# Subtracting the low parts of the experts' down tiles on GpSimd instead of VectorE

## The edit

The low parts of the 128 down tiles are made by GpSimd (`v_low`), the first two before the row of `c` and the first three modulation tiles are loaded. The refills of the modulation ring and the row fetches are then issued between the low parts, two or three tiles after the tile whose product and add free their slots.

```diff
+            def v_low(n):
+                p = FRONT + n
+                g.wait_ge(w_hi, p + 1)
+                nc.gpsimd.tensor_tensor(wp[:, p % 2, 1, :], ring.raw[:, p % R, :], wp[:, p % 2, 0, :].bitcast(F32),
+                                        ALU.subtract).then_inc(v_lo, 1)
+
             for c in range(BEFORE, BEFORE + LEAD):
                 fetch_down(c)
+            v_low(0)
+            v_low(1)
             g.wait_ge(slab_out[2], 16 * TT)
             g.wait_ge(slab_out[3], 16 * TT)
             g.dma_start(M.rows[:, 0, :], d["c_rows"][2].partition_broadcast(P)).then_inc(M.rows_in, 16)
@@
             M.start_mul(g, nc.gpsimd)
 
-            for i in range(M.tiles - MG):
-                g.wait_ge(M.multiplied, i + 1)
-                g.dma_start(M.ring[:, i % MG, :], d["w_mod"][i + 48 + MG]).then_inc(M.ready[i % MG], 16)
-                if BEFORE + LEAD + i < CALLS:
-                    fetch_down(BEFORE + LEAD + i)
+            i = 0
+            for n in range(2, V_TILES + 2):
+                if n < V_TILES:
+                    v_low(n)
+                if n % 4 != 1 and n > 3:
+                    if i < M.tiles - MG:
+                        g.wait_ge(M.multiplied, i + 1)
+                        g.dma_start(M.ring[:, i % MG, :], d["w_mod"][i + 48 + MG]).then_inc(M.ready[i % MG], 16)
+                    if BEFORE + LEAD + i < CALLS:
+                        fetch_down(BEFORE + LEAD + i)
+                    i += 1
+            assert i >= M.tiles - MG
@@
-            def low(n):
-                p = FRONT + n
-                dve.wait_ge(w_hi, p + 1)
-                V.tensor_tensor(wp[:, p % 2, 1, :], ring.raw[:, p % R, :], wp[:, p % 2, 0, :].bitcast(F32), ALU.subtract).then_inc(v_lo, 1)
-
             weigh(0)
             weigh(1)
-            low(0)
             act_low(0)
             act_low(1)
-            low(1)
             m = 0
             for n in range(2, V_TILES):
                 weigh(n)
-                low(n)
                 act_low(n)
                 if n % 4 and m < M.tiles:
                     M.dot(dve, m)
```

## What the kernel has to compute

```python
def peer(h, wq, k1, k2, u, v):
    ...  # per token and head: the 16 best experts and their softmax gates
    def expert_block(args):
        xb, eb, gb = args
        act = jax.nn.gelu(jnp.einsum("pd,ped->pe", xb, jnp.take(u, eb, axis=0)), approximate=False)
        return jnp.einsum("pe,ped->pd", (gb * act).astype(v.dtype), jnp.take(v, eb, axis=0))
...
x = x + mod[5] * peer(modulate(rmsnorm(x, norm_ffn_g[l]), mod[3], mod[4]), *peer_w)
```

## Baseline

| what | value |
|---|---|
| profiled execution | 3709.89 us, span 3707.9 us |
| down tiles: first and last low part start | 1893.4 and 2464.4 us |
| TensorE busy in 2000 to 2100 us | 97.03 us, granted clock 1.00 |
| VectorE busy in 2000 to 2100 us | 84.43 us |
| GpSimd busy in 2000 to 2100 us | 29.99 us |
| DMA share and rate in 2000 to 2100 us | 1.05, 379 GB/s |
| low part of a down tile on VectorE | 1220 ns, x128 |
| in the down part, VectorE alone: gating, activations' low part, modulation product, its accumulator read, row add | 570, 552, 1219, 83, 1281 ns |

### One profiled run, no edit

How to read it: one execution, slowest core, us unless ns; L and a number is a source line. 1 busy time by engine, 2 the same in 40 slices (tenths; PEclk the granted TensorE clock), 3 DMA queues, 4 the chain that set the end, 5 groups by cost and what they waited for, 6 DMA issues and landing times. The chain is left out here.

```text
span 3707.9 us, 46749 instructions
## 1 busy us (share of the span) xinstructions
PE 3422.5 (92%) x17940; PEld 3005.4 (81%) x17940; DVE 2415.1 (65%) x4052; ACT 1508.0 (41%) x2046; POOL 1163.8 (31%) x797
## 2 busy tenths in 40 slices
PE   7999999979989999689979999989899998699998
PEld 6888877768889999679979999977688887678886
DVE  6655544444557999668858888876564576756354
ACT  5555555445343333345523333345442234434222
POOL 1222222127137888444432332320110024320002
PEclk9999999989999999889989999999999999899999
DMA  5111111036338889556699999961223222222331
GB/s 186 55 52 52 37 52 46 29 113 218 130 93 273 304 305 315 193 217 226 248 359 381 380 379 380 379 240 32 63 92 102 93 90 55 50 87 91 97 97 63
DMA packets 263277, 616.56 MB, mean 166 GB/s; under 512 B 93424, under 2 KB 135664, under 8 KB 260880
## 3 DMA queue, kind: packets, MB, share of 16 engines
q1 hardware_dynamic: 203968, 383.72, 31.6%
q0 software_dynamic: 55584, 202.40, 14.6%
q10 hardware_dynamic: 3504, 27.46, 1.9%
HBM read 556.08 MB, written 52.43 MB: 164 GB/s over the span
## 5 line engine op out<-in xcount | busy, mean ns | idle before, releaser
L1398 PE MATMUL peer_banks<-peer_h_parts,peer_w_parts 128*128 128x384 f32 (+1 forms) x3456 | 650.9, 346 | 25.7 <-POOL peer_w_parts L1688 20.4
L1398 PEld LDWEIGHTS peer_banks<-peer_h_parts,peer_w_parts 128*128 128x128 f32 x3456 | 609.4, 190 | 53.1 <-POOL peer_w_parts L1688 31.4
L1398 PE MATMUL peer_banks<-peer_act_parts,peer_w_parts 128*128 128x384 f32 x3072 | 559.9, 340 | 39.2 <-DVE peer_act_parts L2116 38.6
L1398 PEld LDWEIGHTS peer_banks<-peer_act_parts,peer_w_parts 128*128 128x128 f32 x3072 | 536.5, 190 | 60.8 <-DVE peer_w_parts L2121 43.1
L1398 PE MATMUL ffn_ps<-h_parts,ffn_w_parts 128*128 128x512 f32 x1920 | 441.4, 392 | 18.2 <-DVE h_parts L2734 11.0
L1398 PEld LDWEIGHTS ffn_ps<-h_parts,ffn_w_parts 128*128 128x128 f32 x1920 | 363.2, 189 | 95.1 <-DVE ffn_w_parts L2572 15.7
L1398 PE MATMUL ffn_ps<-ffn_hidden,ffn_w_parts 128*128 128x512 f32 x1920 | 438.1, 390 | 1.5 <-DVE ffn_hidden L2641 1.5
L1688 POOL TENSOR_TENSOR peer_w_parts<-slots,peer_w_parts 128x1024 fp32r<-128x1024 f32 x142 | 351.9, 2479 | 274.8 <-ACT peer_w_parts L1851 272.6
L1398 PEld LDWEIGHTS ffn_ps<-ffn_hidden,ffn_w_parts 128*128 128x128 f32 x1920 | 360.4, 188 | 77.7 <-issue 3.1
L1851 ACT ACTIVATE peer_w_parts<-slots 128x1024 fp32r<-128x1024 f32 x272 | 287.5, 1057 | 208.9 <-PE peer_banks L1398 191.1
L2418 ACT ACTIVATE ffn_w_parts<-slots 128x1024 fp32r<-128x1024 f32 x160 | 168.6, 1057 | 310.8 <-PE ffn_ps L1398 303.5
(11 more groups left out here) (585 smaller groups left out, 5853.0 us busy)
## 6 DMA issues: line engine op xcount, KB each, us to landing
slots<-in_peer_u SPq DMA_DIRECT2D x128, 512.0 KB, 4.2
slots<-in_peer_v SPq DMA_DIRECT2D x128, 512.0 KB, 12.5
slots<-in_mlp_w SPq DMA_DIRECT2D x128, 512.0 KB, 3.5
peer_slab<-in_w_mod POOLq DMA_DIRECT2D x96, 512.0 KB, 7.2
peer_acts<-h SPq DMA_DIRECT2D x128, 192.0 KB, 5.1
peer_gates<-peer_slab ACTq DMA_DIRECT2D x16, 1536.0 KB, 13.5
peer_slab<-peer_acts SPq DMA_DIRECT2D x128, 192.0 KB, 11.8
peer_slab<-peer_gates SPq DMA_DIRECT2D x128, 192.0 KB, 11.2
```

The lines of the kernel that those rows point to most:

```text
L1398: last = nc.tensor.matmul(out, w(a, k), x(b, k), start=start and k == ks[0] and n == 0, stop=stop and k == ks[-1] and n == 2)
```

## Measured

The edit cost 2.8% of the run time.

The changed kernel takes 3814.11 us, median of 4 runs (3810.55 to 3816.15), beside 3709.97 us before; the ratio is 1.0279, 95% interval [1.0266, 1.0292]: 104 us slower. The profiled execution has a span of 3808.6 us.

A forecast was written before the change was run, and what follows sets the result against it. The prediction took the transfers to bound the down part; late loads about +9 us, the start +3.4, the first tile 1 us earlier and the end saving 1 at most summed to +10 to +13: 3720 us, range 3708 to 3740.

The forecast's parts named there:

- the 17.1 that the prediction added up: Experts' down part: VectorE works about 4.9 us on three tiles of four and 2.3 on the fourth, against 18.0 of pace.
- GpSimd's budget: Down part: GpSimd's four low parts of 2.48 us plus issues and gaps take about 17.1 us per four tiles, under 18.0.
- The 2.48 us that the prediction took for a subtract: Down part: the time of each low part on GpSimd, counted four times per four tiles.
- the transfers set the pace: Down part: transfers at 378 GB/s start a tile every 4.5 us, so taking 1.22 us per tile off VectorE wins nothing.
- The late modulation loads: Down part: one load in three, issued one tile before its product, stalls TensorE up to 1.8 us per four tiles; +9 us.
- landings would get shorter: Down part: as the queue empties, loads land sooner than 7.2 us, so only 0.3 us per four tiles was taken.
- The start: Start of the down part: c's row, issued behind the second low part, delays the sigmoid and makes tile 2 late: +3.4 us.
- the first down tile came earlier: Start of the down part: the first tile starts 1 us earlier.
- slower to be likeliest, at 0.59: Whole kernel: chance 0.59 of slower, beside 0.32 for within and 0.09 for faster by over 0.2%.

## Review

### Why the prediction was wrong

**The main cause.** In the changed kernel GpSimd's subtract reads SBUF while VectorE runs operations with two inputs in SBUF, and the two don't run side by side: the second waits until the first is done. Per four tiles VectorE has 3 x (0.55 + 0.55 + 1.22 + 0.08 + 1.28) + 1.1 = 12.1 us left and GpSimd 4 x 2.36 = 9.4 us, together 21.5; the measured pace was 4 x 5.31 = 21.2 us, beside 18.0 before, and over 32 groups of four that is about 104 us. The cause was shown from two sides. With the low parts on VectorE and the changed order of loads the kernel took 3709.49 us; a subtract of dead tiles on GpSimd beside it, for which nobody waited, made that 3905.32. And with the subtraction in the changed kernel replaced by fills of the same length that read nothing (2.35 us, same place, same signals; the low parts then stay at zero) it took 3740.34 us instead of 3814.11, and 3706.73 with the modulation loads issued one place earlier as well.

The sum of 21.5 us is an estimate and somewhat high, since the records of neighbouring operations overlap by some 0.1 us. By its busy share VectorE has 11.3 us per four tiles (249.63 us of 400 in the kernel with the fills and the earlier loads), which makes 20.7 with GpSimd's 9.4. Before the change it had 15.4 (342.23 of 400), not the 17.1 that the prediction added up. With the subtracts of dead tiles that makes 24.8, and four tiles took 24.3 us there.

The Trainium skill, "SBUF — State Buffer", "Who interferes with whom", says it: a VectorE instruction with two SBUF inputs contends with a GpSimd instruction that reads SBUF, not with one that only writes it. The traces agree: beside the subtracts the row add reached 3414 ns, beside the fills 1284 ns, and the add whose accumulator lay in PSUM took 1.29 us while it shared 0.8 us with a subtract.

**The step that failed** was GpSimd's budget: "about 17.1 per four tiles ... fits under 18.0". The number is fair, but it treated the two engines as independent. It added GpSimd's operations to its own issues, and never VectorE's to GpSimd's: 11.3 and 9.4 us together are above 18.0. The trace of the kernel before had the warning, in the start of the down part (its timeline: start us, duration us), where GpSimd has one such operation:

```profile
1897.83 2.37 POOL L166 TENSOR_TENSOR peer_slab<-peer_slab 128x1024 f32<-128x1024 f32 x1 [17.12 <-ACT peer_slab L162]
1898.16 2.45 DVE L2111 TENSOR_TENSOR peer_slab<-peer_slab 128x384 f32<-128x384 f32 x1 [1.46 <-DMA peer_slab<-peer_acts]
```

The gating product, 0.55 us in the other tiles, takes 2.45 us and ends 0.41 us after GpSimd's operation, at 1900.61 beside 1900.20. That is 1.9 us for one meeting, and the 128 subtracts that the change brought lengthened VectorE's operations by 238 us in all, 1.9 each. VectorE was relieved of 128 x 1.22 = 156 us. That leaves it 82 us more, and it now also waits 83.5 us for ScalarE's high parts of the activations, where it waited for none before.

The part ahead of it, where GpSimd makes the low parts of the up tiles, showed the same many times. There VectorE has an operation with two inputs in SBUF, in the kernel before (min/median/max in ns):

```profile
L2079 DVE TENSOR_TENSOR h<-peer_iota,peer_selt x48: 1206/1222/3276, 1499.9 to 1836.2; 128x1024 f32<-128x1024 f32 x48
```

Its mean was 1708 ns. The one at 1608.85 us took 2.76 and ended 1.08 us after the subtract that ran from 1608.13 to 1610.53. The 2.48 us that the prediction took for a subtract is a mean from that part, with such waits in it; alone a subtract takes 2.36.

**That the transfers set the pace, so that relief of VectorE wins nothing, was right.** With writes in place of the subtraction and the earlier loads, VectorE was busy 250 us of 400 instead of 342, the transfers moved 380 GB/s as before, and the ratio to before was 0.9999 [0.9990, 1.0009].

**The late modulation loads** were forecast at about +9 us. The mechanism exists and was undersized, and in the changed kernel it was hidden. With fills in place of the subtraction, VectorE waited 101.3 us for these tiles, and the kernel lost 28 us by the ratios (1.0075 with the late loads, 0.9999 with the earlier ones), 34 by the medians, which are of two sets of runs: about 1 us per four tiles. In the changed kernel the slower pace gave the loads time. The latest third was issued 6.6 us before its product and landings took 6.5; VectorE waited 2.1 us in all, and issuing every load one place earlier gave a ratio of 1.0267 [1.0250, 1.0284] beside 1.0279 [1.0266, 1.0292]. The prediction had at most 1.3 us per four tiles (19.3 against 18.0) and took 0.3, because landings would get shorter. That was a guess: with the fills they stayed at 7.2 us.

**The start** was forecast at +3.4 us, because the row of c is loaded only behind the second low part. The order did change: ScalarE's sigmoid started at 1902.46 instead of 1896.68, and TensorE idled 7.2 us before the third tile. But the kernel with the fills and the earlier loads has the same order at the start. TensorE idled 5.9 us there before the third tile, and its ratio to before was 0.9999 [0.9990, 1.0009]: the start shows no cost in the time. Part of the reason may be that the first down tile came earlier, in the changed kernel at 1890.63 us beside 1895.20, where the prediction gave it 1 us. That the transfers, which set the pace, win back the rest during the wait fits this too; no run shows it by itself.

**The range** of 3708 to 3740 us failed with the first step alone: none of its terms could reach 104 us. That the prediction held slower to be likeliest, at 0.59, came true by luck: it gave the late loads and the start as reasons, and neither cost anything that could be measured in the changed kernel.

### What to carry to other kernels

Before moving work from VectorE to GpSimd, sort the operations of both by where their inputs lie: GpSimd operations that read SBUF and VectorE operations with two SBUF inputs must be added in one budget, and the move costs time as soon as that sum exceeds the pace that something else sets. Here 1.22 us left VectorE per tile and 2.36 us came to the common budget, which rose from 15.4 to 20.7 us per four tiles, against a pace of 18.0. Look in the trace before for any place where the two already meet, and compare that operation's maximum and mean with its median; and after freeing an engine, ask whether the next wait (here, for loads issued one or two tiles ahead) was only hidden by the first.

### What the runs showed of the hardware

- VectorE and GpSimd shut each other out for whole instructions, but for some 0.1 us, and in both directions: VectorE's product of 0.55 us took 2.75 us behind a subtract, and GpSimd's subtract of 2.36 us up to 3.36 us behind an operation of VectorE.
- Two fills on GpSimd, 1536 and 1024 columns, about 2.3 us per tile with no SBUF input, left the operations of VectorE that ran beside them at their length (the row add 1275 to 1284 ns).
- A blocked instruction counts as busy. With GpSimd subtracting dead tiles beside VectorE's full work, VectorE shows 399.77 us busy in 400, though its operations by themselves need 15.4 of the 24.3 us that four tiles take there; such a share isn't work, and only the spread of durations within one line tells.
